# Values stationary in column halves and probabilities scaled by GpSimd, in the attention of a two-block transformer kernel

**Profiler page.** One profiled execution on the slowest core, in us unless ns is written; L12 is line 12 of the kernel. 1 busy time (PEld: TensorE's weight loads), 2 busy tenths in 40 slices (PEclk: granted clock), 3 DMA queues, 4 the chain that ended last, 5 costly groups with the idle time before them and its releaser, 6 DMA issues.

```text
span 2955.9 us, 41384 instructions
## 1 busy us (share of the span) xinstructions
PE 2913.9 (99%) x15096; PEld 2451.5 (83%) x15096; DVE 1511.9 (51%) x3195; ACT 838.7 (28%) x1963; POOL 1934.9 (65%) x2192
## 2 busy tenths in 40 slices
PE   9999999999999999999999999999999999999999
PEld 8888888888888878888888888888888888888887
DVE  3444345577711775777124736663234654673332
ACT  1221223322211533222012226562102214563110
POOL 6656554899977788999775861226778673213776
PEclk9999999999999999999999999999999999999999
DMA  4222221222222222222323320112233331111222
GB/s 147 82 90 82 88 86 59 79 100 93 100 96 90 79 86 75 97 100 99 107 86 129 107 86 30 37 37 72 100 114 114 104 100 61 37 36 44 93 94 92
DMA packets 71497, 251.99 MB, mean 85 GB/s; under 512 B 8576, under 2 KB 9600, under 8 KB 70528
## 3 DMA queue, kind: packets, MB, share of 16 engines
q1 hardware_dynamic: 66976, 234.91, 23.8%
q10 hardware_dynamic: 4320, 14.42, 1.3%
HBM read 239.87 MB, written 2.10 MB: 82 GB/s over the span
## 4 chain that ended last, share of the span: by engine, by line
PE 91%; DVE 4%; POOL 2%; issue 2%; ACT 1%; DMA 0%; DVEq 0%; ACTq 0%; SPq 0%; POOLq 0%
PE bank L421 24%; PE bank L423 24%; PE bank L422 24%; PE bank L2148 4%; PE bank L2133 2%; POOL w_lo L2501 1%; PE bank L461 1%; PE bank L448 1%; PE bank L453 1%; PE bank L1537 1%; PE bank L449 1%; PE bank L2114 1%; DVE at_st L2241 1%; POOL w_hi L2497 1%; PE bank L1833 0%
## 5 line engine op out<-in xcount | busy, mean ns | idle before, releaser
L2501 POOL TENSOR_TENSOR w_lo<-w_raw,w_hi 128x256 fp32r<-128x256 f32 x1728 | 1401.0, 841 | 36.1
L2497 POOL TENSOR_SCALAR w_hi<-w_raw 128x1024 fp32r<-128x1024 f32 x432 | 491.3, 1137 | 954.2 <-PE bank L423 859.7
L421 PE MATMUL bank<-in_hi,w_hi 128*128 128x512 f32 x1408 | 554.7, 394 | 0.7 <-POOL w_lo L2501 0.7
L423 PE MATMUL bank<-in_hi,w_lo 128*128 128x512 f32 x1408 | 548.9, 390 | 0.0
L422 PE MATMUL bank<-in_lo,w_hi 128*128 128x512 f32 x1408 | 548.4, 390 | 0.0
L421 PE MATMUL bank<-z_hi,w_hi 128*128 128x512 f32 x976 | 391.9, 402 | 0.0
L423 PE MATMUL bank<-z_hi,w_lo 128*128 128x512 f32 x976 | 381.0, 390 | 0.0
L422 PE MATMUL bank<-z_lo,w_hi 128*128 128x512 f32 x976 | 380.2, 390 | 0.0
L423 PEld LDWEIGHTS bank<-in_hi,w_lo 128*128 128x128 f32 x1408 | 264.3, 188 | 55.4
L421 PEld LDWEIGHTS bank<-in_hi,w_hi 128*128 128x128 f32 x1408 | 264.6, 188 | 53.8 <-issue 1.1
L422 PEld LDWEIGHTS bank<-in_lo,w_hi 128*128 128x128 f32 x1408 | 264.7, 188 | 52.7
(11 more groups left out here) (459 smaller groups left out, 5136.9 us busy)
## 6 DMA issues: line engine op xcount, KB each, us to landing
w_raw<-in_units SPq DMA_DIRECT2D x434, 512.0 KB, 3.4
o_all<-in_cmp_w ACTq DMA_DIRECT2D x4, 1024.0 KB, 5.8
x_res<-in_x ACTq DMA_DIRECT2D x4, 512.0 KB, 7.9
bias<-in_bias ACTq DMA_DIRECT2D x8, 256.0 KB, 2.6
mem_in<-in_mem ACTq DMA_DIRECT2D x2, 1024.0 KB, 7.8
nsa_q_hi<-nsa_q_hi SPq DMA_DIRECT2D x16, 128.0 KB, 2.3
nsa_q_lo<-nsa_q_lo SPq DMA_DIRECT2D x16, 128.0 KB, 2.3
out<-x_res ACTq DMA_DIRECT2D x4, 512.0 KB, 2.6
```

What stands on the lines that cost most here:

```text
L421: pe.matmul(out, hi[:, w], rh, start=start and n == 0, stop=False)
L423: last = pe.matmul(out, lo[:, w], rh, start=False, stop=stop and n == len(tiles) - 1)
L2497: d = c.s.unit_hi.on(pool.tensor_scalar(c.w_hi[s][:, :], c.w_raw[s][:, :], 1.0, 0.0, ALU.mult, ALU.add))
L2501: last = pool.tensor_tensor(c.w_lo[s][:, w], c.w_raw[s][:, w], c.w_hi[s][:, w].bitcast(F32), ALU.subtract)
```

**Starting point.**

| | us |
|---|---|
| kernel before, median of 3 runs | 2959.41 (2959.12 to 2960.02) |
| the profiled execution, its own time | 2957.38 |
| span of its profile | 2955.9 |
| TensorE matmuls busy, of the span | 2913.9 (99%) |
| TensorE weight loads busy | 2451.5 (83%) |
| VectorE busy | 1511.9 (51%) |
| ScalarE busy | 838.7 (28%) |
| GpSimd busy | 1934.9 (65%) |

**Computes.**

```python
def second_block(x, mem, ...):
    for l in range(DEPTH):                       # 2 layers
        h = _rmsnorm(x, norm_g[l])
        z = h @ w_in[l]                          # queries, keys, values, gates of all branches
        ...
        o_a = _nsa(nsa_q, nsa_kv, nsa_gate, ...) * jax.nn.silu(nsa_silu)
        o_b = _fox(fox_qkv, fox_f, ...) * jax.nn.silu(fox_silu)
        o_m = _memory_xattn(mem_q, mem_kv, ...) * jax.nn.silu(mem_silu)
        ...                                      # gated merge of the three, w_out, residual

def _nsa(...):                                   # 8 heads of 64, 2 groups of keys and values
    # per block of 128 queries: compressed keys (31), selected keys, window keys
    p_c = _masked_softmax(s, cmp_end[None, :] <= t[:, None]);  o_c = einsum(p_c, v_c)
    p_s = _masked_softmax(...);                                o_s = einsum(p_s, vg)
    p_w = _masked_softmax(s, wmask);                           o_w = einsum(p_w, vw)
    g = jax.nn.sigmoid(gate)
    o = g[..., 0, :] * o_c + g[..., 1, :] * o_s + g[..., 2, :] * o_w

def _fox(...):                                   # 8 heads of 64, causal, with a forget bias
    s = einsum(q, k) * scale + cq[..., None] - c[:, :, None, :]
    return einsum(_masked_softmax(s, causal), v)

def _memory_xattn(...):                          # 4 heads of 128 over 256 memory tokens
    return einsum(softmax(einsum(q, k) * scale), v)
```

**Modification.**

- Outputs by feature. For sel, win and fox the values (128 keys x 64 features) become the stationary operand and the turned probabilities (128 keys x 128 queries) the moving one. The two heads of a pair are done side by side: head 0 writes partitions 0 to 63 of the bank, head 1 partitions 64 to 127, matmul by matmul in turns. cmp, sel and win add up in bank 5, fox and mem lie in bank 6, for a pair of query tiles. ScalarE copies the finished columns to `o_cols`, and VectorE multiplies these with the silu gate; the turning of outputs (`pe_back`) is gone, and so are VectorE's stores (`dve_store`).
- Since a row of the output is no longer on a partition, the probabilities are scaled before they are turned: by GpSimd (`pool_scale`) with the reciprocal of the sum and the gate, for cmp by VectorE.
- The turn comes three steps after the logits instead of two, the values five instead of four; there are four buffers of probabilities and five of turned ones instead of three and three.
- While the attention runs, GpSimd splits 12 weight units in six parts each, one part after each scaling.

```diff
@@ tasks
-        out = [Task(layer, n, i, 0, "cmp")] + [Task(layer, n, i, j, kind) for j in range(2) for kind in ("sel", "win")]
-        return out + [Task(layer, n, i, j, "fox") for j in range(2)] + [Task(layer, n, i, 0, "mem")]
+        out = [Task(layer, n, pair, i, 0, "cmp")] + [Task(layer, n, pair, i, j, kind) for kind in ("sel", "win", "fox") for j in range(2)]
+        return out + [Task(layer, n, pair, i, 0, "mem")]
...
+P_RING, PT_RING = 4, 5
+TURN_AFTER, VALUES_AFTER = 3, 5
+COLUMNS_OUT = {15: [("nsa", 0)], 5: [("fox", 1), ("mem", 1)]}
@@ pe_attend
-        if 0 <= now - 4 < TASKS:
-            pe_output(pe, c, tasks[now - 4])
-        if 0 <= now - 2 < TASKS:
-            pe_turn(pe, c, tasks[now - 2])
+        if 0 <= now - VALUES_AFTER < TASKS:
+            pe_output(pe, c, tasks, tasks[now - VALUES_AFTER])
+        if 0 <= now - TURN_AFTER < TASKS:
+            pe_turn(pe, c, tasks[now - TURN_AFTER])
...
-        if n and step in BACK:
-            pe_back(pe, c, layer, n - 1, BACK[step], 6 if now == TASKS + 7 else 7)
@@ pe_turn
-    pe.wait_ge(*c.s.exponentials[t.t])
+    pe.wait_ge(*scaled(c, t))
@@ pe_output
-    for s, v in enumerate(values):
-        m = pe.matmul(o, pt[:, s * P:s * P + P], v, start=s == 0, stop=s == len(values) - 1)
+    if t.kind in SIDE_BY_SIDE:
+        both = [tasks[t.index - 2], t]
+        sides = [values_of(c, x) for x in both]
+        for s in range(t.tiles):
+            for x, side in zip(both, sides):
+                rows = slice(x.j * HD, (x.j + 1) * HD)
+                m = pe.matmul(c.bank[u][rows, cols], side[s], c.at_pt[x.index % PT_RING][:, s * P:s * P + P], start=first and s == 0,
+                              stop=s == t.tiles - 1, skip_group_check=True)
+    else:
+        for s, v in enumerate(values_of(c, t)):
+            m = pe.matmul(c.bank[u][:, cols], v, c.at_pt[t.index % PT_RING][:, s * P:s * P + P], start=first and s == 0,
+                          stop=s == t.tiles - 1, skip_group_check=True)
@@ act_attend, new
+def act_columns_out(act, c, layer, kind, n, pair):
...
+    act.wait_ge(*c.s.weighted[last])
+    if n:
+        act.wait_ge(*c.s.gated["back", layer, n - 1, of])
+    bank = c.bank[6 if of else 5][:, :].rearrange("p (t q) -> p t q", q=P)
+    src = bank[:, 2 * of - 2:2 * of, :] if of else bank[:, a:b + 1:b - a, :]
+    c.s.columns_out.on(act.activation(c.o_cols[of][:, a:b + 1:b - a, :], src, ACT.Copy), (kind, layer, n, pair))
@@ dve_attend
-        if 0 <= now - 5 < TASKS:
-            dve_store(dve, c, tasks[now - 5])
+        if 0 <= now - 2 < TASKS:
+            dve_total(dve, c, tasks[now - 2])
+            if tasks[now - 2].kind == "cmp":
+                dve_scale_cmp(dve, c, tasks[now - 2])
...
+def dve_total(dve, c, t):
+    st, step = c.at_st[t.index % 6], c.s.dve_step
+    dve.wait_ge(*c.s.exponentials[t.t])
+    if t.kind == "cmp":
+        step.on(dve.tensor_scalar(st[:, 6:8], st[:, 4:6], 0.5, None, ALU.max), ("total", t.t))
+    else:
+        step.on(dve.reciprocal(st[:, 8:9], st[:, 4:5]), ("total", t.t))
@@ GpSimd, new
+def pool_scale(pool, c, t):
+    st, p = c.at_st[t.index % 6], probabilities(c, t)
+    pool.wait_ge(*c.s.dve_step["total", t.t])
+    if t.which is not None:
+        col = 3 * t.n + 12 * t.j + t.which
+        m = pool.tensor_scalar(p[:, 0:t.keys], p[:, 0:t.keys], st[:, 8:9], c.gate[:, t.i, col:col + 1], ALU.mult, ALU.mult)
+    else:
+        m = pool.tensor_scalar(p[:, 0:t.keys], p[:, 0:t.keys], st[:, 8:9], None, ALU.mult)
+    d = c.s.scaled.on(m, t.t)
+
+def pool_attend(pool, c, layer, first):
+    tasks, parts = tasks_of(layer), iter(())
+    for now in range(TASKS + 2):
+        if 0 <= now - 2 and tasks[now - 2].kind != "cmp":
+            pool_scale(pool, c, tasks[now - 2])
+        if now in GATE_SPLITS:
+            parts = pool_split_parts(pool, c, first + GATE_SPLITS[now])
+        next(parts, None)
+
+def pool_split_parts(pool, c, u):
+    s = u % SLOTS
+    pool.wait_ge(*c.s.unit_loaded[s][u])
+    pool.wait_ge(*c.s.unit_multiplied[u - SLOTS])
+    for half in range(2):
+        w = slice(half * D // 2, (half + 1) * D // 2)
+        d = c.s.unit_hi.on(pool.tensor_scalar(c.w_hi[s][:, w], c.w_raw[s][:, w], 1.0, 0.0, ALU.mult, ALU.add))
+        yield
+    pool.wait_ge(*d)
+    for quarter in range(4):
+        w = slice(quarter * D // 4, (quarter + 1) * D // 4)
+        last = pool.tensor_tensor(c.w_lo[s][:, w], c.w_raw[s][:, w], c.w_hi[s][:, w].bitcast(F32), ALU.subtract)
+        if quarter == 3:
+            c.s.unit_split.on(last, u)
+        yield
```

More of the change, by code:

```diff
@@ L116, in __init__ @@
         self.prepared, self.gate_rows, self.short_turned_out = new("layer_prepared"), new("gate_rows_ready"), new("short_turned_copied_out")
-        self.gated = new("output_gated")
+        self.gated, self.columns_out = new("output_gated"), new("output_columns_out")
+        self.cmp_scaled, self.scaled = new("compressed_probabilities_scaled"), new("probabilities_scaled_by_pool")
         self.widened = new("factor_widened")
@@ L322, in block_two @@
         a = Area(self.nc, work)
-        self.at_p = [a.take(f"at_p{j}", [P, T]) for j in range(3)]
-        self.at_pt = [a.take(f"at_pt{j}", [P, T]) for j in range(3)]
-        self.o_rows = [[a.take(f"o_rows{s}{j}", [P, TT, P]) for j in range(3)] for s in range(2)]
+        self.at_p = [a.take(f"at_p{j}", [P, T]) for j in range(P_RING)]
+        self.at_pt = [a.take(f"at_pt{j}", [P, T]) for j in range(PT_RING)]
+        self.o_cols = [a.take(f"o_cols{j}", [P, TT, P]) for j in range(3)]
         assert a.at <= FREE, a.at
@@ L2009, with __init__ @@
 class Task:
-    def __init__(self, layer, n, i, j, kind):
-        self.layer, self.n, self.i, self.j, self.kind = layer, n, i, j, kind
+    def __init__(self, layer, n, pair, i, j, kind):
+        self.layer, self.n, self.pair, self.i, self.j, self.kind = layer, n, pair, i, j, kind
         self.q = slice(i * P, i * P + P)
@@ L2018, in __init__, with tile @@
         self.index = self.t = None
+TILE_PAIRS = ((0, 3), (1, 2))
+SIDE_BY_SIDE = ("sel", "win", "fox")
 def tasks_of(layer):
-    def tile(n, i):
-        out = [Task(layer, n, i, 0, "cmp")] + [Task(layer, n, i, j, kind) for j in range(2) for kind in ("sel", "win")]
-        return out + [Task(layer, n, i, j, "fox") for j in range(2)] + [Task(layer, n, i, 0, "mem")]
+    def tile(n, pair, i):
+        out = [Task(layer, n, pair, i, 0, "cmp")] + [Task(layer, n, pair, i, j, kind) for kind in ("sel", "win", "fox") for j in range(2)]
+        return out + [Task(layer, n, pair, i, 0, "mem")]
     out = []
     for n in range(4):
-        for a, b in ((0, 3), (1, 2)):
-            for pair in zip(tile(n, a), tile(n, b)):
-                out += pair
+        for pair, (a, b) in enumerate(TILE_PAIRS):
+            for both in zip(tile(n, pair, a), tile(n, pair, b)):
+                out += both
     for index, t in enumerate(out):
@@ L2058, in probabilities, with with_values, out_columns @@
 def probabilities(c, t):
-    return c.cmp_p[t.index % 2] if t.kind == "cmp" else c.at_p[t.index % 3]
+    return c.cmp_p[t.index % 2] if t.kind == "cmp" else c.at_p[t.index % P_RING]
+def with_values(c, tasks, t):
+    return tasks[t.index + 2] if t.kind in SIDE_BY_SIDE and t.j == 0 else t
+def out_columns(t):
+    slot = int(t.i > 1) if t.pair == 0 else t.i - 1
+    return slice(t.i * P, t.i * P + P) if t.kind in ("cmp", "sel", "win") else slice((slot + 2 * (t.kind == "mem")) * P, (slot + 2 * (t.kind == "mem") + 1) * P)
 def pe_attend(pe, c, layer):
@@ L2086, in pe_attend @@
             pe_merge_unit(pe, c, layer, z, 0, 5)
[L2089 to L2096, removed]
 def pe_logits(pe, c, t):
@@ L2135, in pe_turn, with pe_output @@
     c.free[u] = c.s.turned_out[t.t]
-def pe_output(pe, c, t):
-    u = 5 + t.index % 2
-    o, pt, values = c.bank[u][:, 0:t.width], c.at_pt[t.index % 3], values_of(c, t)
+def pe_output(pe, c, tasks, t):
+    if with_values(c, tasks, t) is not t:
+        return
+    u = 6 if t.kind in ("fox", "mem") else 5
+    cols = out_columns(t)
     if t.index == 0:
@@ L2145, in pe_output @@
     pe.wait_ge(*c.s.turned_out[t.t])
-    pe_free(pe, c, u)
-    for s, v in enumerate(values):
-        m = pe.matmul(o, pt[:, s * P:s * P + P], v, start=s == 0, stop=s == len(values) - 1)
+    first = t.kind in ("cmp", "fox") and t.i == TILE_PAIRS[t.pair][0]
+    if first:
+        pe_free(pe, c, u)
+    if t.kind in SIDE_BY_SIDE:
[10 more added lines that the diff above has]
+                          stop=s == t.tiles - 1, skip_group_check=True)
     c.s.weighted.on(m, t.t)
-    c.free[u] = c.s.stored[t.t]
+    if t.i == TILE_PAIRS[t.pair][1] and t.kind in ("win", "mem"):
+        c.free[u] = c.s.columns_out["nsa" if t.kind == "win" else "mem", t.layer, t.n, t.pair]
 def act_attend(act, c, layer):
@@ L2155, in act_attend @@
     for now in range(STEPS):
-        if 0 <= now - 2 < TASKS:
-            t = tasks[now - 2]
+        if 0 <= now - TURN_AFTER < TASKS:
```

(63 more changed lines are left out.)

**Estimate beforehand.** TensorE was taken to set the end in the two attention stages, busy 49.07 of 50 us. Gross savings of 63 us less 23 us of new waits gave net 40 us off: 2919 us, range 2893 to 2949.

**After the run.** New time over old: 1.0133, so slower.

| | us |
|---|---|
| kernel before, median of 4 runs | 2959.26 (2956.99 to 2960.02) |
| changed kernel, median of 4 runs | 2997.65 (2996.18 to 3000.93) |
| ratio, 95% interval | 1.0133 (1.0115 to 1.015) |
| span of the changed kernel's profile | 2999.1 |

A forecast was written before the change was run, and what follows sets the result against it.

The forecast's parts named there:

- The turn one step later would hide most of the scaling: Attention stages: GpSimd scaling takes 0.3 to 0.6 us, at times behind a split part of up to 0.84 us, mostly hidden.
- 23 us for new waits of every kind: Attention stages: a faster TensorE waits for its exponentials and copies, above all around short cmp tasks, 23 us.
- The column halves run at the same time: Values of sel, win and fox, 960 passes: overlapping halves remove 480 passes, 54 us, of which 70%, 38 us, counted.
- The turning of outputs and the waits for VectorE's `o_rows` go: Attention stages: 96 turns of outputs go, 10.6 us, and TensorE's waits for VectorE, 7.0 us a stage, 14 us.
- ScalarE is the next limit: Attention stretch of 50 us: 39 us left for ScalarE's 33.61 us of work; 48 output copies, some 0.4 us each, added.
- The strongest way to the other side: Attention stages: halves do not overlap, longer chain costs 0.2 us in 256 tasks, 51 against 25 us saved: 2985; slower 0.09.

**Why the prediction was wrong.**

The kernel took 2997.65 us against 2959.26 before, where 2919 (2893 to 2949) was forecast. The main cause is the scaling of the probabilities by GpSimd, a step between every exponential and its turn (the transpose on TensorE): with the scaling, and the turn's wait for it, left out, so that the outputs stay unscaled, the kernel took 2937.94 us. So the scaling costs 59.7 us, while all the rest of the change gives 21. Step by step:

- **The turn one step later would hide most of the scaling, 0.3 to 0.6 us each. This step failed, twice.** The sizes were taken from the weight split (1.14 us for 1024 columns), an instruction with two operations. For sel and win, with two factors, that came near: 453 to 774 ns for 128 to 512 columns. For fox and mem, with a single factor, GpSimd took 603 to 1560 ns. Giving these a second factor of 1.0, the same numbers computed, brought the time to 2957.93 us, 39.7 less. And the scaling was counted as a latency, with a part of a weight split ahead of it only at times, where it is work in a queue: with the split parts between the scalings cut to one column, the time was 2958.86 us, 38.8 less. TensorE's waits for the scalings, 62.7 us, fell to 35.3 and 40.7. The two gains do not add up (78.5 against 59.7 for the whole scaling). A turn waits for the sum of what is queued ahead of it, so that taking away either part can free the same turn; that fits, but both together were not tried.
- **The term that this made too small: 23 us for new waits of every kind.** TensorE waits 62.7 us for GpSimd's scalings alone. Its idle time, the span less its busy time, went from 42.0 to 90.9 us although 14 us of old waits went away, so some 63 us are new.
- **The waits came with a loss of clock; this was not thought of.** TensorE's granted clock was 1.00 in both attention stages before, and again with the scaling left out; in the changed kernel it was 0.96. Behind waits of 0.24, 0.61 and 1.27 us in a row it stood at 0.52 for 4 us, TensorE busy throughout. It was at half speed for 41 us of the two stages in all, so an estimate of at most 20 of the 59.7 us came by way of the clock, less where TensorE would have waited in any case. No run changed the clock alone: that the waits brought it down is read from their order in time and from the kernels without them.
- **The column halves run at the same time: right, and the gain a little smaller than counted.** 70% of 54 us, 38 us of TensorE's time, were counted. A pass is one of the two instructions of a float32 matmul. Within a group, two passes, one in each half, go through in 0.11 us, where one took 0.112 before; with the heads one behind the other, passes in one half still took 0.109 each. The Trainium skill, page "TensorEngine Tiling (Array Packing)", section Overview, gives an upper bound of 2 times for a small dimension of at most 64. Within a group the trace agrees: two passes took 0.224 us before and take 0.11 now. Over all 960 passes the time went from 107 to 67 us (with the scaling left out, so that no wait falls into a group), since the last pass of a group takes 0.20 us. And each of the 96 groups begins 0.09 us later than before, 9 us that the forecast did not have. That leaves 31 us.
- **The turning of outputs and the waits for VectorE's `o_rows` go, 10.6 and 14 us: right.** Neither is in the trace after.
- **ScalarE is the next limit: borne out by the waits, the size only in part.** These gains add up to some 31 + 10 + 14 = 55 us, and without the scaling 21 arrived at the end. Of the 34 us between them, 18 are new idle time of TensorE: its idle time was 46.3 us, against 42.0 before with the 14 for `o_rows` in it. Its listed waits were mostly for ScalarE's copies and exponentials (20.3 us, 3.6 before) and no longer for GpSimd; in a stretch of 50 us, of which two weight units take 11, ScalarE was busy 35.60 us. Some 4 us are clock lost outside the attention stages. The other 12 the trace does not resolve: a pass is listed with 0.27 us where the next can start after 0.11, so waits below some 0.16 us do not show. That it is ScalarE rather than its order with VectorE's maxima was not tried by a run that relieves ScalarE.
- **The strongest way to the other side** had the right half in it, a longer chain through VectorE and GpSimd at 0.2 us a task, 51 us, where 59.7 were measured. It was tied to halves that do not overlap, which they do, and got too low a chance for that: the chain alone was enough to make the kernel slower.

The hop is not only a matter of GpSimd's speed. With VectorE doing the same scalings, in 379 instead of 927 ns and 546 instead of 774, the time was 2976.41 us, still 17 above before, since they now stood ahead of the next row maximum. With GpSimd's scalings cut to one column it was 2946.5 us, 8.6 us above the kernel without them.

What stays open: how much would be left with two factors and without the split parts in the queue together; and how TensorE's new waits without the scaling divide between ScalarE and VectorE.

**What to carry to other kernels.**

Work moved to an idle engine is free only if no one waits for it. A step put between two stages of a pipeline costs its duration and everything that its engine has queued ahead of it, at each task; look at the longest form of the instruction on that engine, not at a similar one, before it is placed there. And where one engine is 98% busy, see how far the next one stands behind it: ScalarE was at 33.61 of 50 us, with 11 of the 50 in weight units that give it little to do, and even with the scaling left out TensorE then waited 20.3 us for it.

**What the chip showed that had not been expected.**

- On GpSimd a scaling with a single factor takes 603, 927, 1245 and 1560 ns for 128, 256, 384 and 512 columns, with two factors 453, 556, 663 and 774: 2.5 against 0.84 ns for a column more. A second factor of 1.0 brought 927 to 477 and 1560 to 689. VectorE shows no such gap (351, 379, 420 and 658 ns with one factor, 351, 432, 551 and 546 with two).
- Two float32 passes with 64 stationary columns each, one in each column half, go through in 0.11 us together; one behind another in one half they take 0.109 us each. A group of such passes pays at both ends: behind a pass of 512 columns its first pass starts after 0.32 us instead of 0.23, and what follows its last pass starts after 0.20 us instead of 0.11. So 4 passes take 0.37 us against 0.45 before, and 16 take 1.02 against 1.79.
- A few waits of TensorE, 0.24, 0.61 and 1.27 us within 4 us, were followed by the 1.2 GHz level for several microseconds, though TensorE was busy in nearly all of them.
